# Turning the relative-position bias after the queries and keys, instead of before them, in the second attention branch

## The edit

Within `attnB`, TensorE transposes the queries and keys straight after the value projection, and turns the bias behind that. VectorE normalises queries and keys straight after their mean squares, and adds the mask to the turned bias behind that. TensorE now waits for the last copy of transposed queries and keys before the first turned block (they share the banks), and for the last masked block before the scores. No instruction of work is added or taken away, and no data moves elsewhere.

```diff
--- before.py
+++ after.py
@@ -724,16 +724,6 @@
                         tokens_major(units[1], 512, nq)
                         tokens_major(units[2], 512, NT)
                         tokens_major(units[3], 512, nq)
-                    if br == 1:
-                        pe.wait_ge(S["arena_in"], 16 * arena_in_count(r))
-                        for j in range(4 * LT):
-                            if j >= 4:
-                                pe.wait_ge(S["bias_ready"], at("bias_ready", j - 3))
-                            nc.tensor.matmul(bank[4 + j % 4][:, :], turn[:, :],
-                                             a["bias"][:, j // 4, 2 * (j % 4):2 * (j % 4) + 2, :], start=True, stop=True)\
-                                .then_inc(S["bias_turned"], 1)
-                        pe.wait_ge(S["bias_ready"], at("bias_ready", 4 * LT))
-
                     j = 0
                     for i in range(NT):
                         pe.wait_ge(S["prep_qk"], at("prep_qk", i + 1))
@@ -748,6 +738,15 @@
                             last.then_inc(S["qk_T"], 1)
                             j += 1
                     pe.wait_ge(S["qk_copied"], at("qk_copied", j))
+                    if br == 1:
+                        pe.wait_ge(S["arena_in"], 16 * arena_in_count(r))
+                        for j in range(4 * LT):
+                            if j >= 4:
+                                pe.wait_ge(S["bias_ready"], at("bias_ready", j - 3))
+                            nc.tensor.matmul(bank[4 + j % 4][:, :], turn[:, :],
+                                             a["bias"][:, j // 4, 2 * (j % 4):2 * (j % 4) + 2, :], start=True, stop=True)\
+                                .then_inc(S["bias_turned"], 1)
+                        pe.wait_ge(S["bias_ready"], at("bias_ready", 4 * LT))
 
                     def scores(m):
                         i, c = PAIRS[l][m]
@@ -1627,15 +1626,6 @@
                                              AX.X, ALU.add))
                         v.tensor_scalar(a["ss"][:, i, 0:nh], a["ss"][:, i, 0:nh], 1.0 / HD, EPS, ALU.mult, ALU.add)\
                             .then_inc(S["prep_var"], 1)
-                    dve.wait_ge(S["arena_in"], 16 * arena_in_count(r))
-                    if br == 1:
-                        for j in range(4 * LT):
-
-                            dve.wait_ge(S["bias_turned"], at("bias_turned", j + 1))
-                            v.tensor_tensor(a["bias"][:, j // 4, 2 * (j % 4):2 * (j % 4) + 2, :],
-                                            bank[4 + j % 4][:, :].rearrange("p (h k) -> p h k", h=2),
-                                            a["mask"][:, j // 4, :].unsqueeze(1).broadcast_to([P, 2, SEQ]), ALU.add)\
-                                .then_inc(S["bias_ready"], 1)
                     for i in range(NT):
                         w = kw + (512 if i < nq else 0)
                         nh = w // HD
@@ -1665,6 +1655,15 @@
                             link(v.tensor_tensor(qk, qk, cos[:, i, :].unsqueeze(1).broadcast_to([P, nh, HD]), ALU.mult))
                             v.tensor_tensor(a["qk"][:, i, 0:w], a["qk"][:, i, 0:w], a["tmp"][:, 0:w], ALU.add)\
                                 .then_inc(S["prep_qk"], 1)
+                    dve.wait_ge(S["arena_in"], 16 * arena_in_count(r))
+                    if br == 1:
+                        for j in range(4 * LT):
+
+                            dve.wait_ge(S["bias_turned"], at("bias_turned", j + 1))
+                            v.tensor_tensor(a["bias"][:, j // 4, 2 * (j % 4):2 * (j % 4) + 2, :],
+                                            bank[4 + j % 4][:, :].rearrange("p (h k) -> p h k", h=2),
+                                            a["mask"][:, j // 4, :].unsqueeze(1).broadcast_to([P, 2, SEQ]), ALU.add)\
+                                .then_inc(S["bias_ready"], 1)
                     if br == 1:
                         dve.wait_ge(S["bias_ready"], at("bias_ready", 4 * LT))
 
```

## The program it belongs to

```python
def _neighbourhood_attention(q, k, v, kc, vc, rpb):
...
    qg = q.reshape(B, rows, GRID_W, H, dh)
    kg = k.reshape(B, rows, GRID_W, H, dh)[:, row_idx]
    vg = v.reshape(B, rows, GRID_W, H, dh)[:, row_idx]
    s = jnp.einsum('brqhd,brjkhd->bhrqjk', qg, kg).astype(jnp.float32) * scale
...
    bias = rpb[:, dr[:, None, :, None], dc[None, :, None, :]]
    s = jnp.where(col_valid[:, None, :], s + bias[None].astype(jnp.float32), NEG)
    s = s.reshape(B, H, rows, GRID_W, kh * GRID_W)
    s_ctx = jnp.einsum('brqhd,bchd->bhrqc', qg, kc).astype(jnp.float32) * scale
    p = jax.nn.softmax(jnp.concatenate([s, s_ctx], axis=-1), axis=-1).astype(v.dtype)
...

def _token_mixers(h, hc, p, cos, sin, last):
...
    qb = _rmsnorm(_heads(qB, B_HEADS), p['qn_b'])
    kb = _rmsnorm(_heads(kB, B_HEADS), p['kn_b'])
    ckb = _rmsnorm(_heads(ckB, B_HEADS), p['kn_b'])
    cvb = _heads(cvB, B_HEADS)
    oB = _neighbourhood_attention(qb, kb, _heads(vB, B_HEADS), ckb, cvb, p['rpb_b'])
...

def reference(x, c, ctx, c_ctx, ...):
...
    for i in range(DEPTH):               # DEPTH = 2
        x, ctx = _layer(x, ctx, c_act, cctx_act, p, cos, sin, i == DEPTH - 1)
    return x
```

## Baseline

| quantity | value |
|---|---|
| time, median of 3 runs | 3792.51 us (3786.78 to 3794.13) |
| the profiled execution's own time | 3793.84 us |
| span of the profiled execution | 3792.0 us |
| busy: TensorE / VectorE / ScalarE / GpSimd | 3106.0 / 1951.6 / 802.5 / 903.9 us |
| `attnB`, layer 1: value projection starts; first scores start | 209.97 us; 258.99 us |
| `attnB`, layer 2: value projection starts; first scores start | 2549.06 us; 2594.84 us |
| granted TensorE clock, mean of the span | 0.963 |

### Its profile

How to read it: one execution, slowest core, us unless ns; L and a number is a source line. 1 busy time by engine, 2 the same in 40 slices (tenths; PEclk the granted TensorE clock), 3 DMA queues, 4 the chain that set the end, 5 groups by cost and what they waited for, 6 DMA issues and landing times. The chain is left out here.

```text
span 3792.0 us, 28408 instructions
## 1 busy us (share of the span) xinstructions
PE 3106.0 (82%) x9458; PEld 1516.4 (40%) x9458; DVE 1951.6 (51%) x4414; ACT 802.5 (21%) x2174; POOL 903.9 (24%) x826
## 2 busy tenths in 40 slices
PE   6989898999898777777777777798989986777776
PEld 3444545444443222222323222444547772232222
DVE  1464534011247676676766765354442156676754
ACT  2344332100211111111111111233332021111111
POOL 0010000000014444444444444110000004444442
PEclk8989998999999999999999999999999998999999
DMA  5112523222229999999999999612533419999998
GB/s 197 35 37 92 181 88 111 79 84 70 70 88 420 422 419 421 409 409 422 412 421 408 421 412 421 245 55 75 200 108 106 144 67 414 422 419 421 414 421 335
DMA packets 226888, 985.57 MB, mean 260 GB/s; under 512 B 18883, under 2 KB 71029, under 8 KB 128437
## 3 DMA queue, kind: packets, MB, share of 16 engines
q0 software_dynamic: 113792, 815.86, 52.3%
q1 hardware_dynamic: 110928, 167.26, 13.1%
q10 hardware_dynamic: 2020, 0.62, 0.1%
HBM read 982.64 MB, written 1.05 MB: 259 GB/s over the span
## 5 line engine op out<-in xcount | busy, mean ns | idle before, releaser
L1030 PE MATMUL banks<-ring,arena 128*128 128x512 f32 x1840 | 867.3, 616 | 286.9 <-ACT arena L1407 286.9
L1030 PE MATMUL banks<-arena 128*128 128x512 f32 x1232 | 582.5, 617 | 221.5 <-ACT arena L1407 221.5
L1923 DVE SCALAR_TENSOR_TENSOR arena<-ring,arena 128x1024 f32<-128x1024 f32 x460 | 559.4, 1225 | 361.8 <-DMA ring<-in_peer_uv,arena 358.6
L552 POOL DMA_INDIRECT arena<-in_peer_uv,arena x308 | 348.9, 1133 | 1449.0 <-POOLq L591 1014.3
L552 POOL DMA_INDIRECT ring<-in_peer_uv,arena x460 | 521.6, 1134 | 615.5 <-PE banks L1030 597.2
L1030 PEld LDWEIGHTS banks<-ring,arena 128*128 128x128 f32 x1840 | 339.4, 193 | 813.5 <-ACT arena L1407 463.3
L1407 ACT ACTIVATE arena<-ident,arena 128x128 f32<-128x128 f32 x768 | 266.2, 393 | 1588.6 <-DVE arena L1930 1588.6
L674 PE MATMUL banks<-hT,ring 128*128 128x512 f32 (+1 forms) x1536 | 529.5, 499 | 2.8 <-ACTq L1417 2.8
L1923 DVE SCALAR_TENSOR_TENSOR arena<-arena 128x1024 f32<-128x1024 f32 x308 | 375.5, 1225 | 276.6 <-DMA arena<-in_peer_uv,arena 275.2
L1030 PEld LDWEIGHTS banks<-arena 128*128 128x128 f32 x1232 | 227.8, 194 | 572.1 <-ACT arena L1407 308.4
L674 PEld LDWEIGHTS banks<-hT,ring 128*128 128x128 f32 x1536 | 291.8, 192 | 220.6 <-issue 198.8
(11 more groups left out here) (233 smaller groups left out, 2599.2 us busy)
## 6 DMA issues: line engine op xcount, KB each, us to landing
ring<-in_w_mod SPq DMA_DIRECT2D x24, 2048.0 KB, 9.7
ring<-in_w_in SPq DMA_DIRECT2D x34, 1024.0 KB, 5.5
ring<-in_w_in SPq DMA_DIRECT2D x16, 2048.0 KB, 8.1
ring<-in_w_pq SPq DMA_DIRECT2D x8, 2048.0 KB, 8.0
ring<-in_w_oc SPq DMA_DIRECT2D x8, 1024.0 KB, 7.9
ring<-in_w_out SPq DMA_DIRECT2D x4, 2048.0 KB, 7.7
ring<-in_peer_uv,arena POOLq DMA_INDIRECT x460, 13.6
arena<-in_peer_uv,arena POOLq DMA_INDIRECT x308, 13.7
```

The costliest lines, as they stand in the source:

```text
L552: pool.indirect_dma_start(out=slots[k % R], out_offset=None, in_=table, in_offset=bass.IndirectOffsetOnAxis(ap=e["idx"][:, i, k % PK:k % P ...
L1030: last = nc.tensor.matmul(bank[i % 2 + 2 * c][:, :], e["diag"][:, g % DB, :], slots[k % R][:, D + 512 * c:D + 512 * (c + 1)], start=(k % P ...
L1923: v.scalar_tensor_tensor(out=e["junk"][:, g % 2, :], in0=slots[(g - first) % R][:, 0:D], scalar=1.0, in1=e["tok"][:, i, :], op0=ALU.mult, ...
```

## Expected

VectorE was taken to set the pace behind TensorE; moving 11 us of normalisation into its idle time should save 7.7 us in layer 1, 5.6 in layer 2 and 0.9 at first scores, 14.2 us together: 3778.3 us (3772 to 3786).

## On the chip

The edit hardly moved the run time (-0.45%).

The changed kernel takes 3773.82 us (median of seven runs, 3768.67 to 3778.05), the kernel before on the same chip 3790.07 us (median of seven, 3784.6 to 3795.77): 16.25 us less, a ratio of 0.9955 with a 95% interval of 0.9946 to 0.9965.

The account below looks back on a forecast made before the run.

Parts of the forecast that it names:

- the prediction's sum: Second-branch attention stages: gains of 7.7 us in layer 1, 5.6 in layer 2 and 0.9 at the first scores, together 14.2 us.
- both gains reach the end: Whole kernel: the gains of layers 1 and 2 shorten the total time in full, 14.2 us, as engines meet after every stage.
- the normalisation fits under the projection with 7 us to spare: VectorE during the value projection: 11 us of normalisation fits into its 18.27 us of idle time, some 7 us left over.
- The prediction's sum of copies, turns, last addition and hand-overs: Projection's end to first scores: layer 1 takes 13.7 us (4.3, 7.0, 0.7, 1.7) instead of 21.45, layer 2 12.6 instead of 18.21.
- an estimated 1.7 us for the last value tile's copy and the hand-overs: Layer 1, between value projection and scores: the last value tile's copy and the hand-overs between steps add 1.7 us.
- the first pair of scores in layer 1 would come 0.9 us sooner at the full clock: First scores in layer 1: they took 3.78 us against 1.99 in layer 2; a busy TensorE brings the first pair 0.9 us sooner.
- The case in which transposes with waits drop the clock and the turns run at half of it: TensorE before the scores: clock falls to 0.50, turns cost 7 us more per layer, transposes some 2; near 3796 us, no separate chance.

## Review

### Why the kernel got faster, and where the prediction's sum fell short

**The main cause.** The kernel gained 16.25 us because VectorE's normalisation of queries and keys left the stretch between the end of the value projection and the first scores ("the stretch" from here on) and now runs beside the projection: the stretch got 8.78 us shorter in layer 1 and 6.52 us in layer 2, 15.30 of the 16.83 us by which the two second-branch stages got shorter. In the old order VectorE, which executes in program order, stood before the turned bias for 18.27 us in layer 1, with the normalisation ready behind that wait. The turned bias could not come sooner, because TensorE worked through the value projection first. The normalisation, 11 us in layer 1, then ran between the projection and the first scores. In the new order it runs under the projection (218.58 to 229.66 us, with the projection from 208.22 to 235.80 us). With VectorE's order changed alone, and TensorE's as it was, the kernel took 3772.93 us, no more than the 3773.82 us of the whole change; this is the run that shows the cause. With 5.0 and 3.9 us of extra work ahead of the normalisation the old order became 8.0 us slower (3797.66 us), while with the same work the new order's stretch stayed at 12.67 and 11.69 us.

The gain is less than the 11 us that were moved, since the transposes and copies had been hidden for the most part beside the normalisation:

```profile
245.22 0.24 DVE L1643 RECIPROCAL arena<-arena 128x16 f32<-128x16 f32 x1
...
248.19 1.13 PE L747 MATMUL banks<-ident,arena 128*128 128x128 f32 x8 [3.62 <-DVE arena L1649]
...
250.85 1.97 PE L747 MATMUL banks<-ident,arena 128*128 128x128 f32 x8 [1.53 <-DVE arena L1649]
```

These rows are of the kernel before in layer 1: L1643 begins the normalisation, L747 are the transposes, in groups of eight for one tile of tokens. Its 21.45 us were 7.68 us of turns and mask additions, 11.07 us of normalisation (245.22 to 256.29 us) and only 2.70 us of last transposes and copies. In the changed kernel transposes and copies stand alone and take 4.75 us, and turns and additions 7.92 us, together 12.67 us.

The Trainium skill states in "PSUM — Partial Sum Buffer", section "Engine vs sequencer instructions", that the queues of ScalarE, VectorE and GpSimd are strictly first in, first out. The trace agrees with it: 18.27 us of idle time on VectorE with 11 us of ready work behind the wait.

**That both gains reach the end.** The prediction took the gains of both layers to reach the end in full, since the engines meet after every stage. They did: with layer 1 alone changed the time fell by 9.9 us where that layer's second-branch stage got 10.2 us shorter (101.59 to 91.35 us), and the stage of layer 2 stayed at 81.24 us, against 81.16 before.

**That the normalisation fits under the projection with 7 us to spare.** Measured: 6.1 us in layer 1 and, from 2550.61 to 2561.26 us, 10.6 us in layer 2. The 7 us were VectorE's idle time less the 11 us, and that idle time lasted until the first mask addition, 1.1 us after the projection's end. With 5.0 and 3.9 us of it used up by extra work both stages kept their length within 0.25 us.

**The size of the stretch was the mis-sized term.** The prediction's sum of copies, turns, last addition and hand-overs expected 13.7 and 12.6 us for the stretch; it is 12.67 and 11.69 us, so the gain there is 8.78 and 6.52 us and not 7.7 and 5.6. In layer 1 the eight copies take 4.02 us, not 4.3, the turns 7.13 us, the last addition 0.69 us, and what the sum had as an estimated 1.7 us for the last value tile's copy and the hand-overs is the remaining 0.83 us: 0.68 us from the first transpose to the first copy, and 0.15 us between the later steps. The copy of the value tile adds nothing to it: with VectorE's order changed alone, where that tile had been copied 7.7 us earlier, the first copy also starts 0.69 us after the first transpose. So that estimate was twice the measured time, and the copies were 0.3 us too high.

**The clock.** The prediction said that the first pair of scores in layer 1 would come 0.9 us sooner at the full clock. It did: VectorE takes up the first pair (L1682 before, L1681 after) 1.25 us after the start of the scores instead of 2.20 us, 0.95 us sooner, and the third pair (L759 before, L758 after) starts 3.84 us after the first instead of 4.80 us. The rows of the kernel before, whose scores start at 258.99 us, then of the changed kernel, where they start at 248.47 us:

```profile
261.19 0.69 DVE L1682 SCALAR_TENSOR_TENSOR arena<-banks,arena 128x512 f32<-128x512 f32 x1 [4.89 <-PE banks L759]
...
263.79 1.13 PE L759 MATMUL banks<-arena 64*128 64x512 f32 x4 [1.01 <-DVE arena L1688]
```

```profile
249.72 0.69 DVE L1681 SCALAR_TENSOR_TENSOR arena<-banks,arena 128x512 f32<-128x512 f32 x1 [1.30 <-PE banks L758]
...
252.31 1.13 PE L758 MATMUL banks<-arena 64*128 64x512 f32 x4 [1.86 <-DVE arena L1687]
```

From the first scores to the end of the stage the changed kernel needs 51.54 us and the old one 52.82 us, 1.28 us less; the cause of the remaining 0.3 us stays open. In the old order TensorE idled 3.62 us before the first group of eight transposes and 1.53, 0.78 and 0.78 us between the groups. The first group still took 1.13 us, the other three 1.97 us each; from 250 to 256 us the granted clock was 0.50, the 1.2 GHz level, and the first two pairs of scores took 3.78 us. In the new order TensorE idles 1.10 us at most, the clock is 1.00, the 2.4 GHz level, over the whole stretch, and the first two pairs take 1.99 us. The case in which transposes with waits drop the clock and the turns run at half of it did not come about: the turns take 7.13 us in either layer, against 7.03 us before.

The Trainium skill, "TensorE: Matmul & The Clock Gate", section "What's actually happening", describes the clock as throttled to 1.2 GHz by default and released by activity; both levels show here. The same page of the Trainium skill, section "Part 4: PE-mode transpose", says that the full clock does not engage for transposes. Here 32 of them, in 3.66 us, ran at a granted clock of 1.00, which the projection before them already had (1.00 from 208.20 to 235.80 us), and those with waits between them ran at 0.50; whether transposes raise the clock from 0.50 these rows do not show.

All together the sum was 14.2 us and the two stages got 16.83 us shorter; the direction and the place were as forecast, the size was 2.6 us short. The forecast time of 3778.3 us lies 4.5 us above the measured 3773.82 us: 2.05 us of that are the gain (16.25 us by the medians), and 2.44 us are the starting point, since the forecast subtracted from 3792.51 us, and the seven runs of the kernel before have a median of 3790.07 us.

### What to carry to other kernels

Look, on each engine that executes in order, at what stands behind a long wait: work whose inputs are ready there belongs ahead of the wait, and the stretch in which another engine has to be busy anyway (here a 27.7 us projection) is where it hides. Here reordering the engine that waits was enough; the order of turns and transposes on TensorE made no difference. What a move is worth is read between two fixed events, here the end of the projection and the first scores, by adding up the steps that are left: work that had been hidden beside the moved work comes to light, and the gain was 8.8 us for 11 us moved. Extra dummy work at the place in question shows whether it is on the path.

### What was not expected of the hardware

Eight of ScalarE's copies of 128x512 out of PSUM take 4.02 us back to back, 0.50 us from one to the next, although each of them lasts 0.59 to 0.69 us by its own record: in the trace neighbours overlap. In the old order, where waits separate them, a copy lasts 0.585 us. So a chain of copies is shorter than their number times the time of one. And 32 transposes at the full clock, with the copies beside them, take 3.66 us, while in the old order three of the four groups of eight took 1.97 us each, with the granted clock at 0.50 by then: once the waits were gone, TensorE's busy time in the stretch of layer 1 fell from 14.06 to 10.79 us for the same instructions.
